# Matmuls into an unread bank at six stage boundaries of a two-block transformer kernel

## What was changed

A new item `keep_busy` makes TensorE multiply the high part of `p_t` (its first 128x128 as the stationary operand, all 128x512 of it as the moving one) a given number of times into a bank from the ring, and the bank is given back as soon as that is done; nothing reads it. The item waits for the bank and for every half of `p_t` as it is marked ready at that point of the program. It is added before one product of the first block of a stage: 5 matmuls before piece 2 of tile 0 in both MLPs, 5 before piece 0 of tile 1 in both gated embeddings, and in the projection to q, k and v 6 before piece 0 of tile 0 and 14 before piece 0 of tile 1. That makes 40 matmuls at six places.

```diff
--- before.py
+++ after.py
@@ -199,7 +199,7 @@
 
 ENGINES_OF = {
     "load": (), "gain": (), "fetch": (), "store": (), "region": (),
-    "split": ("act", "dve"), "product": ("pe",), "turn": ("pe", "act", "dve"), "lift": ("pe", "act"),
+    "keep_busy": ("pe",), "split": ("act", "dve"), "product": ("pe",), "turn": ("pe", "act", "dve"), "lift": ("pe", "act"),
     "square": ("act",), "rsqrt": ("dve", "pool"), "rows": ("dve",), "gained": ("dve",),
     "add_normed": ("dve",), "add_half": ("dve",), "add_whole": ("dve",), "glu_gate": ("act",), "glu_up": ("dve",),
     "identity": ("pool",), "masks": ("pool",), "table_ones": ("pool",), "bias_rows": ("pe", "dve"),
@@ -411,7 +411,16 @@
                 to.ready[t, first_chunk + c + i] = (item.on("dve"),)
         return item
 
-    def products(blocks, x, epilogue, lead=SPLIT_SLOTS, tail=SPLIT_SLOTS, skew=0, order_of=None):
+    def keep_busy(n):
+
+        bank, freed = banks.take()
+        item = add("keep_busy", times=n, still=p_t.hi[:, 0, 0:P], moving=p_t.hi[:, :, :], to=bank[:, :],
+                   ready=[p_t.ready[t, k] for t in TILES for k in range(2)], bank_freed=freed)
+        banks.give(bank, item.on("pe"))
+        for t in TILES:
+            p_t.free[t] = (item.on("pe"),)
+
+    def products(blocks, x, epilogue, lead=SPLIT_SLOTS, tail=SPLIT_SLOTS, skew=0, order_of=None, busy={}):
 
 
 
@@ -434,6 +443,8 @@
                     chore()
             begun[0] = max(begun[0], b.at[j] + 1)
             advance()
+            if (b is blocks[0]) and (j, t) in busy:
+                keep_busy(busy[j, t])
             item = add("product", split=splits[b.at[j]].on("dve"), bank_freed=freed, first=j == 0, last=j == b.pieces - 1,
                        to=held[b, t][0:n, 0:b.n],
                        still=[(operand.hi[:, k, c0:c0 + n], operand.lo[:, k, c0:c0 + n]) for k in ks],
@@ -1325,7 +1336,7 @@
             for t in TILES:
                 hid.ready[t, k] = hid.ready[t, k + 1] = (item.on("dve"),)
 
-        products(stages["mlp_in", i][:1], lambda b: (x_t, 0), hidden)
+        products(stages["mlp_in", i][:1], lambda b: (x_t, 0), hidden, busy={(2, 0): 5})
         products_by_feature(stages["mlp_in", i][1:], x_t, hidden_by_feature, TILES)
         gain = Gain(gain_at["ffn_post", i], 2)
         products(stages["mlp_out", i], lambda b: (hid, 0),
@@ -1353,7 +1364,7 @@
                 temps.give(buf, v)
                 post_norm_part(t, c, to, v, None, gain, then)
 
-        products(stages["ple", i], lambda b: (x_t if b.name[0] == "gate" else p_t, 0), gated, lead=4, tail=6)
+        products(stages["ple", i], lambda b: (x_t if b.name[0] == "gate" else p_t, 0), gated, lead=4, tail=6, busy={(0, 1): 5})
 
 
 
@@ -1521,7 +1532,7 @@
 
     defer(turn_p, 4)
     defer(set_up, 9)
-    products(stages["qkv"], lambda b: (x_t, 0), qkv, tail=0)
+    products(stages["qkv"], lambda b: (x_t, 0), qkv, tail=0, busy={(0, 0): 6, (0, 1): 14})
 
     totals = {(t, g, c): stat(4) for t in TILES for g in range(2) for c in range(2)}
 
@@ -1730,6 +1741,14 @@
                 last = pe.matmul(it.to, sl, mh, start=False, stop=it.last and end)
             last.then_inc(signal["product.pe"], 1)
 
+        def keep_busy(it):
+            on.wait_all(it.bank_freed)
+            for marks in it.ready:
+                on.wait_all(marks)
+            for i in range(it.times):
+                last = pe.matmul(it.to, it.still, it.moving, start=True, stop=True)
+            last.then_inc(signal["keep_busy.pe"], 1)
+
         def turns(it):
             on.wait_all(it.rows_ready)
             on.wait_all(it.bank_freed)
@@ -1825,7 +1844,7 @@
                 last = pe.matmul(to, weights, values, start=True, stop=True)
             last.then_inc(signal["mix_tokens.pe"], 1)
 
-        work = {"product": product, "turn": turns, "lift": turns, "ws_turn": turns, "turn_columns": turns, "spread_scale": spread_scale,
+        work = {"keep_busy": keep_busy, "product": product, "turn": turns, "lift": turns, "ws_turn": turns, "turn_columns": turns, "spread_scale": spread_scale,
                 "bias_rows": bias_rows,
                 "forget": forget, "forget_rows": forget_rows, "forget_sum": forget_sum, "fox_score": fox_score, "swa_score": swa_score,
                 "values_by_head": values_by_head, "diff_score": diff_score, "weigh": weigh, "mix_tokens": mix_tokens}
```

## What the kernel has to compute

```python
def second_block(x, p, ...):
    h = x
    for i in range(2):
        a = _rmsnorm(h, g_mix_pre[i])
        m = _chunked_gmlp(a, ...) if i == 0 else _diff_attention(a, ..., b_w_qkv, ...)
        h = h + _rmsnorm(m, g_mix_post[i])
        f = _sqrelu_mlp(_rmsnorm(h, g_ffn_pre[i]), f_w_up[i], f_w_down[i])
        h = h + _rmsnorm(f, g_ffn_post[i])
        gate = jax.nn.sigmoid(_rmsnorm(h, g_ple_pre[i]) @ ple_w_gate[i] + ple_b_gate[i])
        e = gate * (p[i] @ ple_w_proj[i])
        h = h + _rmsnorm(e, g_ple_post[i])
    return h
```

## Where the time went without the edit

| | |
|---|---|
| median of 3 runs | 1313.42 us (1311.89 to 1313.71) |
| profiled execution, its own time | 1317.88 us |
| profiled execution, span | 1316.1 us |
| mean granted TensorE clock | 0.976 |
| TensorE busy | 1246.2 us, 95% |
| VectorE busy | 786.2 us, 60% |
| ScalarE busy | 655.0 us, 50% |
| MLP of layer 0, before piece 2 of tile 0 | TensorE idle 2.87 us, until 711.83, for the low part of a weight piece; clock 1.00 |
| MLP of layer 1, the same place | idle 1.89 us, until 1093.07, same cause; clock 1.00 |
| projection to q, k, v, before piece 0 of tile 0 | idle 2.89 us, until 930.85 |
| the same stage, before piece 2 of tile 0 | idle 4.82 us, until 939.98, for the low part of a weight piece |
| clock in 940 to 944 us, and in 947 to 950 us | 0.50, 1.00 |

### Profiler output for the unedited kernel

How to read it: one execution, slowest core, us unless ns; L and a number is a source line. 1 busy time by engine, 2 the same in 40 slices (tenths; PEclk the granted TensorE clock), 3 DMA queues, 4 the chain that set the end, 5 groups by cost and what they waited for, 6 DMA issues and landing times.

```text
span 1316.1 us, 18714 instructions
## 1 busy us (share of the span) xinstructions
PE 1246.2 (95%) x7425; PEld 1069.1 (81%) x7425; DVE 786.2 (60%) x1242; ACT 655.0 (50%) x1025; POOL 85.6 (7%) x134
## 2 busy tenths in 40 slices
PE   7999999997999999999998999999799779999997
PEld 7999998585777799988786998887576467998875
DVE  5565554377666756544667665537676447665455
ACT  6454434454554645443655554435465436554434
POOL 3000001031000000000100000001003210000000
PEclk9999999898999999999999999999898789999999
DMA  8675555262334647655755555647453226556542
GB/s 233 180 235 164 186 180 150 82 195 80 97 121 154 205 138 231 194 181 162 237 179 172 188 184 179 214 151 206 144 193 109 83 64 208 177 172 206 185 141 81
DMA packets 112615, 218.52 MB, mean 166 GB/s; under 512 B 7314, under 2 KB 12450, under 8 KB 112400
## 3 DMA queue, kind: packets, MB, share of 16 engines
q1 hardware_dynamic: 111248, 214.62, 51.6%
q0 software_dynamic: 1280, 2.71, 1.4%
HBM read 216.22 MB, written 1.08 MB: 165 GB/s over the span
## 4 chain that ended last, share of the span: by engine, by line
PE 79%; DVE 9%; ACT 5%; issue 3%; DMA 2%; POOL 1%; DVEq 0%; POOLq 0%; SPq 0%; ACTq 0%
PE bank L1728 25%; PE bank L1730 25%; PE bank L1729 25%; DVE weights_lo L2013 3%; PE bank L1739 2%; ACT weights_hi L1844 2%; ACT prob L1985 1%; ACT prob L1918 1%; DMA weights_raw<-in_ple_w_proj 1%; ACT squares L1863 1%; PE bank L1818 1%; DVE h L2071 1%; DVE row L2031 1%; DVE prob L2341 1%; DMA h<-in_x 0%
## 5 line engine op out<-in xcount | busy, mean ns | idle before, releaser
L2013 DVE TENSOR_TENSOR weights_lo<-weights_raw,weights_hi 128x1024 fp32r<-128x1024 f32 (+1 forms) x396 | 468.4, 1198 | 327.2 <-ACT weights_hi L1844 326.2
L1844 ACT ACTIVATE weights_hi<-weights_raw 128x1024 fp32r<-128x1024 f32 (+1 forms) x396 | 402.3, 1033 | 320.6 <-PE bank L1730 284.8
L1728 PE MATMUL bank<-x_t_hi,weights_hi 128*128 128x256 f32 (+1 forms) x1088 | 309.8, 285 | 1.8 <-DVE weights_lo L2013 1.8
L1730 PE MATMUL bank<-x_t_hi,weights_lo 128*128 128x256 f32 (+1 forms) x1088 | 307.6, 283 | 0.0
L1729 PE MATMUL bank<-x_t_lo,weights_hi 128*128 128x256 f32 (+1 forms) x1088 | 307.2, 282 | 0.0
L1728 PE MATMUL bank<-weights_hi,x_t_hi 128*128 128x512 f32 (+3 forms) x584 | 242.6, 415 | 24.0 <-DVE weights_lo L2013 17.3
L1729 PE MATMUL bank<-weights_lo,x_t_hi 128*128 128x512 f32 (+3 forms) x584 | 232.5, 398 | 0.0
L1730 PE MATMUL bank<-weights_hi,x_t_lo 128*128 128x512 f32 (+3 forms) x584 | 231.0, 396 | 0.0
L1728 PEld LDWEIGHTS bank<-x_t_hi,weights_hi 128*128 128x128 f32 x1088 | 205.4, 189 | 2.7 <-DVE weights_lo L2013 2.2
L1729 PEld LDWEIGHTS bank<-x_t_lo,weights_hi 128*128 128x128 f32 x1088 | 205.8, 189 | 0.1
L1730 PEld LDWEIGHTS bank<-x_t_hi,weights_lo 128*128 128x128 f32 x1088 | 205.2, 189 | 0.0
(11 more groups left out here) (300 smaller groups left out, 1320.4 us busy)
## 6 DMA issues: line engine op xcount, KB each, us to landing
weights_raw<-in_ffn_w_in SPq DMA_DIRECT2D x80, 512.0 KB, 4.6
weights_raw<-in_f_w_up SPq DMA_DIRECT2D x64, 512.0 KB, 4.2
weights_raw<-in_f_w_down SPq DMA_DIRECT2D x64, 512.0 KB, 4.7
weights_raw<-in_ffn_w_out SPq DMA_DIRECT2D x44, 512.0 KB, 4.6
weights_raw<-in_w_in SPq DMA_DIRECT2D x32, 512.0 KB, 3.8
weights_raw<-in_b_w_qkv SPq DMA_DIRECT2D x24, 512.0 KB, 4.7
weights_raw<-in_a_w_in SPq DMA_DIRECT2D x16, 512.0 KB, 5.1
weights_raw<-in_ple_w_gate SPq DMA_DIRECT2D x16, 512.0 KB, 4.4
```

Of the source, the lines that this page charges most:

```text
L1728: pe.matmul(it.to, sh, mh, start=it.first and i == 0, stop=False)
L1730: last = pe.matmul(it.to, sl, mh, start=False, stop=it.last and end)
L1844: act.activation(it.hi, it.source, ACT.Copy).then_inc(signal["split.act"], 1)
L2013: dve.tensor_tensor(it.lo, it.source, it.hi.bitcast(F32), ALU.subtract).then_inc(signal["split.dve"], 1)
```

## Measured

New time over old: 1.0051, so slower.

The changed kernel takes 1319.45 us (median of 4 runs, 1317.22 to 1321.41) beside 1312.66 us for the kernel before (1311.85 to 1313.71). The ratio is 1.0051, with a 95% interval of 1.0032 to 1.0069, so it is 6.7 us slower, between 4 and 9. The 40 added matmuls at 0.23 us are 9.2 us of work.

What follows compares the result with a forecast made beforehand. TensorE, busy 95% of the span, was taken to bound these stages; 0.9 + 0.8 for the gated embeddings, 7 for the 14, less 0.7 for the six gave +8 us, 1321.4 us, 8 times in 10 between 1315.5 and 1327.

Steps and rivals of the forecast that it cites:

- the group of 14 matmuls ahead of tile 1 in the projection to q, k and v: Projection, before tile 1: no wait to fill; costs 6.2 to 9 us, say 7, delaying q and k of tile 1.
- a new wait and the work: Projection, before tile 1: TensorE idles 3 us for the embedding's split, then spends 3.2 us on 14 matmuls at full clock.
- The clock term: Projection, the 14 matmuls: up to 6 us instead of 3.2 us if the idle time takes the clock down.
- let the delay pass in full: Attention behind the projection: q and k of tile 1 come some 7 us later, all counted in the total.
- a way to a faster time: Projection and attention: clock stays up, ScalarE and VectorE get ahead, ending at 1311 us; faster by over 0.2% 0.06, within 0.08.
- the two groups in the gated embeddings: Gated embeddings before tile 1: hardly a wait, so five matmuls each cost 0.9 us in layer 0, 0.8 us in layer 1.
- The hidden groups: Both MLPs (five matmuls, 1.15 us) and projection start (six, 1.4 us): they fit inside existing idle times.
- 0.7 us off for the six: Projection start: clock perhaps held up for the next twelve matmuls, little won before a VectorE-ended wait, 0 to 1 us.
- the five in the MLP of layer 0: MLP, before piece 2 of tile 0: 1.15 us inside idle time at a clock already full; no cost, no gain.

## Looking back

### Why the prediction was right, and which terms were off

The forecast was 1321.4 us with a range of 1315.5 to 1327 us, 8 us slower; measured were 1319.45 us and 6.7 us. The steps, one by one:

**The main cause is the group of 14 matmuls ahead of tile 1 in the projection to q, k and v.** The change without them takes 1314.04 us, a ratio of 1.0008 to the kernel before (0.9993 to 1.0024), against 1.0051 for the whole change; the 14 without any of the others take 1322.77 us, a ratio of 1.0073. The prediction said that there was no wait for them to fill, because the product behind them started at once in the trace of before, and that is what the runs show.

**The loss has two halves, a new wait and the work, and both count.** The item asks for the transposed embedding of the next layer, whose transposes TensorE has issued just before. ScalarE and VectorE split it first, and TensorE stands idle 2.82 us. The prediction said 3 us for this and 3.2 us for the work at full clock; the work took 3.44 us in the timeline, of which 3.28 us passed before the next product began. With the same 14 matmuls on an operand that was ready, the wait went and the time was 1317.73 us, a ratio of 1.0031 (1.0019 to 1.0044); with one matmul in place of 14, the work went, the wait of 2.83 us stayed, and the time was 1316.40 us, a ratio of 1.0029 (1.0017 to 1.0041). Counted from the 1.0008 of the change without the 14, the halves add 0.0023 and 0.0021, or 3.0 and 2.8 us, and together 0.0044, where the two at once add 0.0043. Each of these steps is known only to about 0.002, so the close agreement is in part chance. That each half costs something is shown by the times: their medians lie 3.7 and 2.4 us above that of the change without the 14. That TensorE loses both in full when both are there is shown by the stretch from the transposes to the next product, which is 0.35 us in the kernel before, 3.71 us with the work alone, 3.73 us with the wait and one matmul, and 6.71 us with both.

TensorE did not pass over the waiting item to the product behind it, although that product had its operands. The Trainium skill says the same in "TensorE: Matmul & The Clock Gate", under "Step-by-step: what each phase is for": only weight loads are pulled ahead, and matmuls stay in program order. The trace agrees, by the 2.82 us.

**The clock term was a matter of luck, and the prediction gave it some weight.** It took 7 us for the 14 in a span of 6.2 to 9 us, the upper end if the idle time took the clock down. In the profiled execution of the change it did not: from 950 to 954 us the clock was 1.00 and the stretch from the transposes to the next product was 6.71 us, 6.36 us more than before. In two other kernels with the same 14 behind the same wait of 2.82 us it did: with the 14 alone the clock in that stretch was 0.60 and they took 4.80 us, and with the six of the same stage kept beside them 4.89 us. Those stretches are 954.97 - 946.91 = 8.06 us and, with transposes at 943.56, 8.16 us, that is 7.7 and 7.8 us more than the 0.35 us of before. So the span of 6.2 to 9 us held in all three traces, and the likeliest value lay between them.

**The attention gives back about 1 us, in the traces by way of the clock.** The prediction let the delay pass in full, and named as a way to a faster time that the clock might fall less in the attention; that happened, on a small scale. From the first product of tile 1 in the projection to the third piece in the MLP of layer 1, the kernel before takes 1093.07 - 949.57 = 143.5 us, and the change 1096.14 - 953.68 = 142.5 us; the other traces give 143.4 and 143.0 us for the two kernels without a delay ahead of it and 142.0 to 142.6 us for the four with one. Up to the first product of that MLP, TensorE is busy 117.4 us in the three kernels without a delay and 115.4 to 115.7 us in the five with one, while its idle time, 20.7 to 21.2 us in the three, is 21.7 to 22.1 us in the five. The busy time is shorter because less of it is at half clock: between 96 and 100 us behind that first product of tile 1 the clock is 0.50 in all three traces without a delay and 0.78 to 0.86 in all five with one. Why a later start ends that slow stretch sooner was not tested.

**Of the two groups in the gated embeddings, that of layer 1 was over-sized and that of layer 0 stays open.** Said were 0.9 us for layer 0 and 0.8 us for layer 1. In layer 1 the stretch from piece 2 of tile 0 to piece 2 of tile 1 grew from 9.03 to 9.46 us, by 0.43 us, and that stays to the end: to the start of the last matmul it is 28.87 to 28.91 us in the four kernels with this group and 28.45 to 28.52 us in the four without. In layer 0 the same stretch grew from 7.93 to 8.59 us, by 0.66 us, but not all of it reaches the next stage. From piece 2 of tile 0 to the first product of the projection, the kernels with the six of the projection take 31.62, 31.62, 31.65 and once 32.67 us with this group, and 31.44 and 31.53 us without it. The clock fell at the start of the stage in the one of 32.67 us and in both without the group, and not in the others, so the cost is anything from 0.1 to 1.2 us.

**The hidden groups cost nothing, as said, and what they win is too small for the time to show.** These are the five in both MLPs and the six at the start of the projection. With these alone the time was 1311.84 us, a ratio of 0.9998 (0.9986 to 1.0011). The prediction took 0.7 us off for the six, between 0 and 1 us. They held the clock up for the twelve products behind them, and up to the end of the next wait it won nothing, for the reason given: that wait is ended by VectorE, and it grew from 4.82 to 6.11 us as TensorE reached it earlier. From the first product to the end of this wait it is 9.12 to 9.14 us in all eight traces, with the six or without. These are the windows of the change (behind the stretch its length and TensorE's busy time, the clock before the last two numbers):

```profile
934.00:938.00 4.00, 0.00 (x0) 0.00 (x0) 2.64 (x6) 4.00 (x6) 0.55 (x1) 0.67 0.39 122
938.00:942.00 4.00, 3.04 (x7) 2.33 (x8) 3.97 (x5) 0.38 (x1) 0.00 (x0) 0.50 0.46 144
```

In the idle time of 6.11 us the clock fell, and the products behind it ran at 0.50 as in the kernel before. The half clock ended sooner in the change: from the end of the wait to the transposes of the embedding it is 8.01 us against 9.24 us before. This cannot be put down to the six, since the same stretch is 7.82 to 9.14 us in the five other kernels that have them and 8.73 us in the other one that does not. So no run shows the 0.7 us by itself.

For the five in the MLP of layer 0 the prediction said no gain, because the clock was full already there. It was in the kernel before, but in both other kernels without these five the clock fell about 1.5 us after the wait of 2.87 us had ended, with transposes of 1.06 us in place of 0.60 us. From piece 2 of tile 0 there to piece 2 of tile 0 in the gated embedding these two take 187.75 us, and the kernel before and the five kernels with the group 186.99 to 187.10 us. In the five traces with the group the clock stayed up. So it protects against a loss of about 0.7 us, which does not come in every kernel.

A higher mean clock (0.982 against 0.976 in the two profiled executions; 0.978 on average in 29 further ones of the kernel before) did not come with a lower time: part of the full-speed time went to products that nobody reads.

**That the forecast came within 1.3 us is in part luck.** The terms for the 14, for layer 1 of the gated embeddings and for what passes the attention were each 0.4 to 1 us too high in the traces, and the 6.7 us are known only as 4 to 9 us, so the rest of the difference cannot be shared out.

Left open is how often the clock falls behind the 2.82 us wait. One trace per kernel shows it falling in two of three kernels with the 14 on `p_t`, and not in the one with a single matmul; that it depends on where the wait lies against the changes of the clock is argued, not shown.

### What to carry to other kernels

A matmul put in to keep TensorE busy is sure to be free only where the trace has a wait that is longer than it, with operands that are ready before that wait begins; look up the idle time in front of the very instruction that it will precede, and the time at which its own operand is written. Before filling a wait for the sake of the clock, look at what ends the next one: where another engine does and the wait is long (here 6.11 us), the clock can fall there anyway and the products that are sped up only wait longer. An item that nobody reads still waits for whatever its operand's marks name at that point of the program, and here that wait cost 2.8 us, as much as 12 of its matmuls.

### What the runs showed of the hardware

The same wait of 2.82 us was followed by full clock in one kernel and by half clock in two others, and the 14 matmuls behind it took 3.44, 4.80 and 4.89 us. In the kernel before, a wait of 2.29 us at 1280 us was followed by matmuls of 0.63 us, and one of 2.87 us at 712 us by matmuls of 0.39 us. Behind the wait of 2.30 us in the gated embedding of layer 0 the first five matmuls ran at full clock in seven of the eight traces and the first four in the other, and in four of the eight the clock fell right after them, while TensorE was at work again; behind the wait of 2.29 to 2.30 us in layer 1 the matmuls from the second to the sixth took 0.62 us or more in all eight traces, which is half clock. The length of a wait alone does not tell whether the clock falls, and it can fall after the wait has ended.

The spacing of 128x512 matmuls was 0.43 us at half clock and 0.23 us at full clock (941.42 - 940.57 = 0.85 us for two, 959.16 - 951.05 = 8.11 us for 35, in the projection of the kernel before). The Trainium skill, in "TensorE: Matmul & The Clock Gate" under "Wait — 56ns, not 53.3ns?", states 426.7 and 215.7 ns for that width. The first agrees; the second is some 7% lower than what these traces show, and the measurement decides.
